# One encoder block on 8 cores: a buffer for the halo tokens of each token half

## The chip, the cores and the metric

One Trainium2 chip, 8 cores, one program on all of them. The cores 2b and 2b+1 share batch element b: of its 32 blocks of 128 tokens, one core owns the even and the other the odd ones. Cores 0 to 3 lie on die 0, cores 4 to 7 on die 1. The metric is device microseconds (us) of the slowest core.

## The reference, cut to what matters

A residual stream x of shape (4, 4096, 1024) goes through one block: projections to q, k, v, two GLU halves and two gates; causal differential attention in chunks; beside it a convolution branch; a merge by gates; a layer norm; a squared-ReLU MLP; a second layer norm. The change concerns the convolution branch alone:

```python
glu = glu + b_glu[l]
ga, gb = jnp.split(glu, 2, axis=-1)
u = ga * jax.nn.sigmoid(gb)
u = causal_depthwise_conv(u, dw_kernel[l], dw_bias[l])   # width 31: 30 tokens back
u = jax.nn.silu(layer_norm(u, conv_ln_g[l], conv_ln_b[l]))
conv = jnp.einsum('bsc,cd->bsd', u, w_pw2[l]) + b_pw2[l]
```

A core owns every other block of tokens. Since the convolution looks back 30 tokens, each owned block also needs u of the 32 tokens ahead of it, which belong to the other core's block. Both cores compute these themselves; they are the halo tokens, 16 blocks x 32 = 512 a core, and come as the input `xhT` (1024 x 512, f32).

## The kernel before, in words

The program is five instruction streams, one function each: `program_sp` (DMA queue of SyncE), `program_pool` (GpSimd, which also issues all DMAs that turn f32 into bf16), `program_pe` (TensorE), `program_act` (ScalarE) and `program_dve` (VectorE). The order on each engine is written out by hand and semaphores tie them together. `s_glu` counts finished glu groups, `s_u` those that VectorE has read out of PSUM, `d_...` are raised by 16 by each DMA that has landed.

**The first stage** (about the first 284 us) makes the convolution branch. It has 16 steps `u`. A step is one half of the owned tokens (`hf`, 1024 of 2048) and one chunk `c` of 128 of the 1024 channels; `step(u)` gives hf = u // 4 % 2 and c = 4 (u // 8) + u % 4. So steps 0 to 3 are half 0 with chunks 0 to 3, steps 4 to 7 half 1 with the same chunks, steps 8 to 11 half 0 with chunks 4 to 7, and steps 12 to 15 half 1 with these. In step u, TensorE does

- `glu(u)` (L696): three groups, t = 0 and 1 with 512 owned tokens each (32 matmuls of 128x512 for both), t = 2 with the 256 halo tokens of the half (16 matmuls of 128x256). The weights are `wgl`, four buffers, one for a chunk; the tokens are `xo_bf` and, at t = 2, the single buffer `xh_bf`.
- `conv(u - 2)` (L719): 40 matmuls of 128x128 on `U2`, with weights `Wm`/`Wn` that VectorE builds;
- `stats(u - 3)` (L735): 16 matmuls for mean and square mean.

ScalarE takes the sigmoid of each group (`sgb`, L983), VectorE multiplies into `ust` (L1190). SyncE sends `ust` out to HBM (`ud`, L377) and back in another layout (`U2`, shown as U, L382), and gathers the convolution's results (`zd`, `cm`). GpSimd squares results (`squares`, L530, the tile `ysq`).

**Halo tokens before.** `xh_bf` holds one half, so it is filled four times: in the opening run of DMAs with half 0, and again when the half changes, at u = 4, 8 and 12. These three loads stand in the loop of `program_pool` (L561 to L580), each behind a wait that the last glu group that reads the old half is done (`s_glu` 12, 24, 36). Since GpSimd runs in order, they also stand behind the two `squares` of the step before. TensorE waits for the new half at t = 2 of u = 4, 8 and 12 (L705, L706). Behind the load at u = 4 comes that of a new `wgl` chunk, which waits for `s_glu` 15.

**The opening run** on GpSimd is 11 DMA issues: wgl 0, tokens xt 0 and 1 (`xo_bf`, 512 tokens each), halo half 0, wgl 1, constants `cb` and `cm` (`dwl`), wgl 2 and 3, tokens xt 2 and 3. Then come memsets of `cst` and `invf`, for which VectorE's `tables()` (L1126) waits, ahead of its first glu work.

After this stage come the first head's projections (L817), the pointwise convolution `pw2` (L777), attention (L846, L865, L1047) with projections and gates between, and the MLP (L926, L957).

Of the kernel before, what the change touches and what calls it, by code (L numbers as in the profile page):

```python
# [8 lines left out]
BF16 = mybir.dt.bfloat16  # L9
# [6 lines left out]
KC = 8  # L16
# [109 lines left out]
def declare(nc, es):  # L126
    k = Prog()
# [25 lines left out]
    class Region:  # L153
# [40 lines left out]

    r = Region(xn_at)
    k.wgl = r.several(NG, "wgl", [128, KC, 256], BF16)
    k.xh_bf = r.put("xh_bf", [128, KC, 256], BF16)
    k.sgb = r.several(2, "sgb", [128, 512], F32)
    k.ust = r.several(2, "ust", [128, 8, 8, 20], BF16)
    k.ysq = r.several(2, "ysq", [128, 4, 128], BF16)  # L200
# [1 line left out]
    r = Region(stage)  # L202
# [5 lines left out]
    r = Region(stage)  # L208
# [7 lines left out]
    r = Region(kq_at)  # L216
# [4 lines left out]
    r = Region(late)  # L221
    k.wpw = r.put("wpw", [128, KC, D], BF16)

    r = Region(late)
# [2 lines left out]
    k.zT = r.several(2, "zT", [128, KC, 512], BF16)  # L227
    t_at = r.at
    k.t1 = r.several(NT, "t1_", [128, 512], F32)
    k.bmean = r.put("bmean", [128, 1024], F32)  # L230
    k.brstd = r.put("brstd", [128, 1024], F32)
    k.mean = r.put("mean", [128, 128], F32)
# [4 lines left out]
    r = Region(z_at)  # L237
# [4 lines left out]
    r = Region(t_at)  # L242
# [6 lines left out]
    r = Region(late)  # L249
# [16 lines left out]
    r = Region(xn_at)  # L266
# [8 lines left out]
    r = Region(stage)  # L275
# [4 lines left out]
    r = Region(ra_at)  # L280
# [5 lines left out]
    r = Region(late)  # L286
# [4 lines left out]
    r = Region(kq_at)  # L291
# [3 lines left out]
    r = Region(pt_end)  # L295
# [1 line left out]
    k.W.append(r.put("Wc", [128, 8, 512], BF16))  # L297

    k.s = {name: nc.alloc_semaphore(name) for name in (
        "d_init d_cb d_xt0 d_xt1 d_xt2 d_xt3 d_xn0 d_xn1 d_xn2 d_xn3 d_xh "  # L300
        "d_wgl0 d_wgl1 d_wgl2 d_wgl3 "
        "d_ud0 d_ud1 d_u20 d_u21 d_u22 d_zd d_cr d_wpw d_wqkv0 d_wqkv1 d_wg d_wg7 d_kq0 d_kq1 d_att d_at0 d_at1 d_at2 d_at3 d_pr d_wout d_pre "
        "d_w0 d_w1 d_w2 d_w3 d_w4 d_h1T0 d_h1T1 d_xo0 d_xo1 d_y0 d_y1 d_y2 d_y3 s_pool "
# [15 lines left out]
def phase_tokens(k, kk, hf, t):  # L319

    return k.xo_bf[:, kk, hf * 1024:(hf + 1) * 1024].rearrange("p (j q n) -> p q j n", q=8, n=16)[:, 4 * t:4 * t + 4]
# [10 lines left out]
def step(u):  # L332

    return u // 4 % 2, 4 * (u // 8) + u % 4
# [146 lines left out]
def load_wgl(k, u):  # L481

    if u >= NG:
        k.nc.gpsimd.wait_ge(k.s["s_glu"], 3 * (u + 1))
    k.nc.gpsimd.dma_start(out=k.wgl[u % NG][:, :, :].rearrange("p k n -> p (k n)"), in_=k.w_glu[u]
                          ).then_inc(k.s["d_wgl%d" % (u % NG)], 16)


def load_xt(k, tg):
    k.nc.gpsimd.dma_start(  # L490
        out=k.xo_bf[:, :, tg * 512:(tg + 1) * 512],
        in_=k.xoT[:, tg * 512:(tg + 1) * 512].rearrange("(k p) n -> p k n", p=128),
    ).then_inc(k.s["d_xt%d" % tg], 16)


def load_xh(k, hf):
    k.nc.gpsimd.dma_start(
        out=k.xh_bf[:, :, :], in_=k.xhT[:, hf * 256:(hf + 1) * 256].rearrange("(k p) n -> p k n", p=128),
    ).then_inc(k.s["d_xh"], 16)


def load_wqkv(k, h):
    hb = h % 2
    k.nc.gpsimd.dma_start(out=k.wqkv[hb][:, :, :].rearrange("p k n -> p (k n)"), in_=k.w_qkv[h]).then_inc(k.s["d_wqkv%d" % hb], 16)
# [6 lines left out]
def program_pool(k, units, slots):  # L511
    po, s, cst = k.nc.gpsimd, k.s, k.cst
# [8 lines left out]
    load_wgl(k, 3)  # L521
    load_xt(k, 2)
    load_xt(k, 3)
    po.memset(k.cst[:, 3:4], -0.5)
    for i in range(31):
        po.memset(k.invf[:, i:i + 1], float(np.float32(10000.0) ** np.float32(-(2.0 * i) / 64.0)))
# [3 lines left out]
    def squares(e):  # L530
        cut = group_cut(k, e)
        po.wait_ge(s["s_y"], e + 1)
        if e >= 2:
            po.wait_ge(s["s_stat"], e - 1)
        po.tensor_tensor(out=k.ysq[e % 2][:, :, :], in0=cut, in1=cut, op=ALU.mult).then_inc(s["s_ysq"], 1)
# [23 lines left out]
                     ).then_inc(s["d_xn%d" % tg], 16)  # L559

    for u in range(2 * KC):  # L561
        if u == 4:
            po.wait_ge(s["s_glu"], 12)
            load_xh(k, 1)
        if 4 <= u < KC:
            load_wgl(k, u)
        if u == 8:
            po.wait_ge(s["s_glu"], 24)
            load_xh(k, 0)
        if u == 12:  # L570
            po.wait_ge(s["s_glu"], 36)
            load_xh(k, 1)
        if u >= 2:
            squares(2 * u - 4)
            squares(2 * u - 3)
        if u == 12:
            load_wqkv(k, 0)
            load_wqkv(k, 1)
        if u == 14:
            load_xn(0)  # L580
# [111 lines left out]
def program_pe(k, units, slots):  # L692
    pe, s, P8 = k.nc.tensor, k.s, k.P8


    def glu(u):  # L696
        hf, c = step(u)
        pe.wait_ge(s["d_wgl%d" % (c % NG)], 16 * (c // NG + 1))
        for t in range(3):
            g = 3 * u + t  # L700
            n = 256 if t == 2 else 512
            if c == 0 and t == 0:
                pe.wait_ge(s["d_xt%d" % (2 * hf)], 16)
                pe.wait_ge(s["d_xt%d" % (2 * hf + 1)], 16)
            if u % 4 == 0 and t == 2:  # L705
                pe.wait_ge(s["d_xh"], 16 * (u // 4 + 1))  # L706
            if g >= 2:
                pe.wait_ge(s["s_u"], g - 1)
            for part in range(2):
                for kk in range(KC):  # L710
                    rhs = k.xh_bf[:, kk, :] if t == 2 else phase_tokens(k, kk, hf, t)
                    bank = P8[:, 2 * part + g % 2, 0:n]
                    if t < 2:
                        bank = bank.rearrange("p (q j n) -> p q j n", q=4, n=16)
                    mm = pe.matmul(bank, k.wgl[c % NG][:, kk, part * 128:(part + 1) * 128], rhs,  # L715
                                   start=(kk == 0), stop=(kk == KC - 1))
            mm.then_inc(s["s_glu"], 1)
# [877 lines left out]
```

## Time and profile before

| | |
|---|---|
| time, median of 3 runs | 1752.93 us (1751.58, 1752.93, 1776.3) |
| profiled execution, its own time | 1747.99 us |
| its span (core 2, the slowest) | 1746.9 us |
| span of the fastest core (1) | 1726.4 us |
| TensorE busy, core 2 | 1626.7 us (93%) |
| VectorE, ScalarE, GpSimd busy | 938.3, 762.5, 459.0 us |
| DMA moved | 175.74 MB, mean 101 GB/s |

The profile is of one execution and shows the slowest core unless a core is named. Its time is 4.94 us under the median. PE is TensorE's matmuls, PEld its weight loads, DVE VectorE, ACT ScalarE, POOL GpSimd, SP the DMA queue of SyncE. PEclk is the clock granted to TensorE as a share of 2.4 GHz.

### The profile page before, as it was taken

How to read it: one execution, taken by the hardware profiler on the slowest of the kernel's cores; microseconds unless marked ns; L12 is line 12 of the kernel's file. 1: busy time of each engine (PE TensorE's matmuls, PEld its weight loads, DVE VectorE, ACT ScalarE, POOL GpSimd, SP SyncE). 2: the span in 40 equal slices, each digit the busy share in tenths (PEclk: the TensorE clock that was granted, in tenths of full speed). 3: DMA queues.
4: the chain of work that ended last, by engine and by line, in shares of the span. 5: the costliest groups of instructions: out<-in, count | busy, mean ns of one | idle time of the engine just before them, and what ended most of it. 6: DMA issues, size and time to landing. Idle time of an engine off the chain costs nothing.

```text
span 1746.9 us, 42488 instructions; the slowest of 8 cores (1726.4 to 1746.9 us)
## 1 busy us (share of the span) xinstructions
PE 1626.7 (93%) x15467; PEld 1035.2 (59%) x15584; DVE 938.3 (54%) x2461; ACT 762.5 (44%) x942; POOL 459.0 (26%) x967
## 2 busy tenths in 40 slices
PE   4899995899999999999999999989999999999997
PEld 1566664546777777777777777766544444444443
DVE  4636343745565564755647566466545364472534
ACT  2111111366666666666666666667631121220210
POOL 2123223753343343433434333331100000000000
PEclk9877898999999999999999999999999999999999
DMA  9555378303242344423334020154456456455441
GB/s 140 108 105 121 83 139 161 64 0 65 44 90 44 54 68 67 88 35 53 69 66 88 12 40 16 20 89 144 127 191 178 165 193 181 163 176 167 171 169 72
DMA packets 156298, 175.74 MB, mean 101 GB/s; under 512 B 120256, under 2 KB 133952, under 8 KB 147264
## 3 DMA queue, kind: packets, MB, share of 16 engines
q1 hardware_dynamic: 131520, 109.34, 23.7%
q0 software_dynamic: 24576, 63.68, 19.4%
q8 instruction: 130, 2.13, 0.5%
q14 instruction: 72, 0.59, 0.1%
HBM read 181.10 MB, written 34.60 MB: 123 GB/s over the span
## 4 chain that ended last, share of the span: by engine, by line
PE 81%; DMA 6%; DVE 6%; issue 5%; ACT 1%; POOL 1%; DVEq 0%; ACTq 0%; SPq 0%; POOLq 0%
PE P L817 15%; PE P L865 13%; PE P L926 12%; PE P L957 11%; PE P L846 8%; PE P L715 6%; PE P L826 6%; PE P L777 2%; PE P L883 2%; PE P L730 2%; PE P L946 2%; DMA ud<-ust 1%; DMA xo_bf<-xoT 1%; DMA xh_bf<-xhT 1%; DMA U<-ud 1%
## 5 line engine op out<-in xcount | busy, mean ns | idle before, releaser
L1047 ACT ACTIVATE PT<-P 128x1024 bf16<-128x1024 f32 (+1 forms) x576 | 530.8, 973 | 246.3 <-PE P L846 245.1
L865 PE MATMUL P<-VX,PT 128*128 128x129 bf16 x4352 | 308.8, 221 | 13.4 <-DVE PT L1304 8.0
L865 PEld LDWEIGHTS P<-VX,PT 128*128 128x128 bf16 x4352 | 279.7, 98 | 50.1 <-issue 18.4
L817 PE MATMUL P<-wqkv,xo_bf 128*128 128x384 bf16 x1024 | 197.6, 328 | 4.3 <-DVE rb L1298 4.3
L1294 DVE CAST VX<-P 128x128 bf16<-128x128 f32 x256 | 74.3, 290 | 237.0 <-PE P L817 234.3
L846 PE MATMUL P<-KQ 64*128 64x128 bf16 x4352 | 181.8, 218 | 8.6 <-ACT PT L1047 6.0
L603 POOL TENSOR_TENSOR kq<-ra,rb 128x64 bf16<-128x64 f32 (+1 forms) x256 | 112.4, 439 | 249.9 <-DVE rb L1298 249.5
L1103 ACT ACTIVATE hr<-P 128x512 f32<-128x512 f32 x128 | 75.1, 597 | 219.7 <-PE P L926 209.3
L846 PEld LDWEIGHTS P<-KQ 64*128 64x128 bf16 x4352 | 128.0, 94 | 45.1 <-issue 12.7
L715 PE MATMUL P<-xo_bf,wgl 128*128 128x512 bf16 x512 | 130.6, 420 | 25.5 <-DMA xo_bf<-xoT 25.4
L817 PE MATMUL P<-wqkv,xn 128*128 128x256 bf16 x1024 | 143.8, 276 | 9.3 <-DVE rb L1298 5.7
L817 PEld LDWEIGHTS P<-wqkv,xo_bf 128*128 128x128 bf16 x1024 | 91.4, 98 | 67.2 <-issue 8.6
L1452 DVE TENSOR_TENSOR hidT<-hr 128x512 bf16<-128x512 f32 x128 | 86.3, 690 | 79.4 <-ACT hr L1103 79.4
L826 PE MATMUL P<-xo_bf,wg 128*128 128x512 bf16 x451 | 111.7, 383 | 13.4 <-issue 5.1
L817 PEld LDWEIGHTS P<-wqkv,xn 128*128 128x128 bf16 x1024 | 90.6, 98 | 39.9 <-issue 10.2
L604 POOL TENSOR_TENSOR kq<-rb,ra 128x64 bf16<-128x64 f32 (+1 forms) x256 | 112.6, 440 | 0.0
L715 PEld LDWEIGHTS P<-xo_bf,wgl 128*128 128x128 bf16 x512 | 53.5, 106 | 94.9 <-issue 75.5
L983 ACT ACTIVATE sgb<-P,pv 128x512 f32<-128x512 f32 (+1 forms) x48 | 29.6, 616 | 181.8 <-PE P L715 181.8
L1439 DVE SCALAR_TENSOR_TENSOR h<-h,P 128x512 f32<-128x512 f32 x32 | 20.1, 682 | 159.0 <-PE P L957 150.5
L681 POOL DMA_DIRECT2D y<-h x16 | 8.5, 533 | 362.2 <-DVE h L1364 362.2
L610 POOL TENSOR_SCALAR rs<-rs 128x1 f32<-128x1 f32 x128 | 30.4, 238 | 273.5 <-DVE junk L1319 273.4
L926 PE MATMUL P<-h1T,Wb 128*128 128x512 bf16 x437 | 97.3, 379 | 0.6
(133 smaller groups left out, 2190.3 us busy)
## 6 DMA issues: line engine op xcount, KB each, us to landing
W<-wfb SPq DMA_DIRECT2D x26, 1024.0 KB, 5.1
Wb<-wfb SPq DMA_DIRECT2D x26, 1024.0 KB, 5.3
wfb<-w_ff POOLq DMA_DIRECT2D x16, 1024.0 KB, 8.6
Wc<-wfb SPq DMA_DIRECT2D x12, 1024.0 KB, 5.0
xo<-xown POOLq DMA_DIRECT2D x16, 512.0 KB, 3.7
y<-h POOLq DMA_DIRECT2D x16, 512.0 KB, 2.9
wqkv<-w_qkv POOLq DMA_DIRECT2D x8, 768.0 KB, 9.3
ud<-ust SPq DMA_DIRECT2D x16, 320.0 KB, 5.0
```

Source lines behind the costliest of these rows:

```text
L603: po.tensor_tensor(out=QK[:, :, 0, :], in0=RA[:, cs, 0, :], in1=RB[:, cs, 1, :], op=ALU.subtract)
L604: po.tensor_tensor(out=QK[:, :, 1, :], in0=RB[:, cs, 0, :], in1=RA[:, cs, 1, :], op=ALU.add).then_inc(s["s_qk"], 1)
L715: mm = pe.matmul(bank, k.wgl[c % NG][:, kk, part * 128:(part + 1) * 128], rhs, start=(kk == 0), stop=(kk == KC - 1))
L817: mm = pe.matmul(P8[:, u.bank, c0:384], block_tokens(k, kk, u.i), k.wqkv[u.h % 2][:, kk, c0:384], start=(kk == 0), stop=(kk == KC - 1))
L826: mm = pe.matmul(P8[:, u.bank, :], wg[:, kk, part * 128:(part + 1) * 128], own_tokens(k, kk, u.i // 2), start=(kk == 0), stop=(kk == KC - 1))
L846: mm = pe.matmul(P8[:, 2 * b.buf + c, i * 128:(i + 1) * 128], KQ[64 * c:64 * c + 64, key_block(sl), :], KQ[64 * c:64 * c + 64, 3 * b.j + 1 ...
L865: mm = pe.matmul(P8[:, 4 + b.jj % 2, c * 129:(c + 1) * 129], pt[:, c, i * 128:(i + 1) * 128], k.VX[b.h % 2][:, sl, 0:129], start=(b.first ...
L926: mm = pe.matmul(P8[:, f % 4, :], k.W[q % NW][:, c, (f % 4) * 128:(f % 4 + 1) * 128], k.h1T[:, c, :], start=(c == 0), stop=(c == KC - 1))
L957: mm = pe.matmul(P8[:, 4 * hf + tbl, :], k.hidT[:, 8 * g8 + fl, tbl * 128:(tbl + 1) * 128], k.W[q % NW][:, fl, :], start=(g8 == 0 and fl = ...
L1047: ac.activation(out=k.PT[b.n % NP][:, :, 0:n], in_=P8[:, 2 * b.buf:2 * b.buf + 2, 0:n], func=AF.Exp, bias=0.0, scale=0.125).then_inc(s["s_ ...
L1103: ac.activation(out=k.hr[f % 4][:, :], in_=P8[:, f % 4, :], func=AF.Relu, bias=0.0, scale=1.0).then_inc(s["s_relu"], 1)
L1452: ve.tensor_tensor(out=k.hidT[:, f, :], in0=hr, in1=hr, op=ALU.mult).then_inc(s["s_hid"], 1)
```

## The change

The buffer `xh_bf` becomes two, `xh[0]` for half 0 and `xh[1]` for half 1, each 4 KB a partition. `xh0` stays where `xh_bf` was; `xh1` lies behind the `t1` buffers, in the place of `bmean`, a table that is written when the last glu group has been read. Each half is loaded once and has its own semaphore, `d_xh0` and `d_xh1`. The load of half 1 is issued at the end of the opening run, behind tokens xt 3. The three loads in the loop, with their waits, are gone; TensorE waits for a half at its first use only (u = 0 and u = 4).

```diff
-    k.xh_bf = r.put("xh_bf", [128, KC, 256], BF16)
+    xh0 = r.put("xh0", [128, KC, 256], BF16)
...
     k.t1 = r.several(NT, "t1_", [128, 512], F32)
+    k.xh = [xh0, Region(r.at).put("xh1", [128, KC, 256], BF16)]
     k.bmean = r.put("bmean", [128, 1024], F32)
...
 def load_xh(k, hf):
     k.nc.gpsimd.dma_start(
-        out=k.xh_bf[:, :, :], in_=k.xhT[:, hf * 256:(hf + 1) * 256].rearrange("(k p) n -> p k n", p=128),
-    ).then_inc(k.s["d_xh"], 16)
+        out=k.xh[hf][:, :, :], in_=k.xhT[:, hf * 256:(hf + 1) * 256].rearrange("(k p) n -> p k n", p=128),
+    ).then_inc(k.s["d_xh%d" % hf], 16)
...
     load_xt(k, 3)
+    load_xh(k, 1)
     po.memset(k.cst[:, 3:4], -0.5)
...
     for u in range(2 * KC):
-        if u == 4:
-            po.wait_ge(s["s_glu"], 12)
-            load_xh(k, 1)
         if 4 <= u < KC:
             load_wgl(k, u)
-        if u == 8:
-            po.wait_ge(s["s_glu"], 24)
-            load_xh(k, 0)
-        if u == 12:
-            po.wait_ge(s["s_glu"], 36)
-            load_xh(k, 1)
...
-            if u % 4 == 0 and t == 2:
-                pe.wait_ge(s["d_xh"], 16 * (u // 4 + 1))
+            if c == 0 and t == 2:
+                pe.wait_ge(s["d_xh%d" % hf], 16)
...
-                    rhs = k.xh_bf[:, kk, :] if t == 2 else phase_tokens(k, kk, hf, t)
+                    rhs = k.xh[hf][:, kk, :] if t == 2 else phase_tokens(k, kk, hf, t)
```

In the rows that follow, a number behind a name tells buffers apart: wgl_58 to wgl_61 are the four weight buffers, ysq_67 and ysq_68 the two of the squares, cq_74 and cq_75 what they square, xh_62 is `xh0` and xh_98 is `xh1`.

On GpSimd (POOL), the end of the opening run before:

```order
L485 DMA wgl_60<-w_glu 128x2048
L485 DMA wgl_61<-w_glu 128x2048
L490 DMA xo_bf<-xoT 128x8x512 x2
L524 MEMSET cst 128x1
L526 MEMSET invf 128x1 x31
L527 MEMSET invf 128x1
```

and now:

```order
L486 DMA wgl_60<-w_glu 128x2048
L486 DMA wgl_61<-w_glu 128x2048
L491 DMA xo_bf<-xoT 128x8x512 x2
L498 DMA xh_98<-xhT 128x8x256
L526 MEMSET cst 128x1
L528 MEMSET invf 128x1 x31
L529 MEMSET invf 128x1
```

One DMA issue more stands between the token loads and the memsets.

On GpSimd (POOL), the loop at u = 3 to 5 before:

```order
L535 TENSOR_TENSOR ysq_67<-cq_74 128x512 [waits s_y,s_stat]
L535 TENSOR_TENSOR ysq_68<-cq_74 128x512 [waits s_y,s_stat]
L497 DMA xh_bf<-xhT 128x8x256 [waits s_glu]
L485 DMA wgl_58<-w_glu 128x2048 [waits s_glu]
L535 TENSOR_TENSOR ysq_67<-cq_75 128x512 [waits s_y,s_stat]
L535 TENSOR_TENSOR ysq_68<-cq_75 128x512 [waits s_y,s_stat]
L485 DMA wgl_59<-w_glu 128x2048 [waits s_glu]
```

and now:

```order
L537 TENSOR_TENSOR ysq_67<-cq_74 128x512 [waits s_y,s_stat]
L537 TENSOR_TENSOR ysq_68<-cq_74 128x512 [waits s_y,s_stat]
L486 DMA wgl_58<-w_glu 128x2048 [waits s_glu]
L537 TENSOR_TENSOR ysq_67<-cq_75 128x512 [waits s_y,s_stat]
L537 TENSOR_TENSOR ysq_68<-cq_75 128x512 [waits s_y,s_stat]
L486 DMA wgl_59<-w_glu 128x2048 [waits s_glu]
```

The halo load has gone from between the squares of u = 3 and the weight load of u = 4; the other two loads go in the same way at u = 8 and u = 12.

On TensorE (PE), glu(8) and the first matmuls of conv(6) before (`waits` names the semaphores):

```order
L715 MATMUL P<-xo_bf,wgl_58 128x512 [waits d_wgl0,s_u]
L715 MATMUL P<-xo_bf,wgl_58 128x512 x15
L715 MATMUL P<-xo_bf,wgl_58 128x512 [waits s_u]
L715 MATMUL P<-xo_bf,wgl_58 128x512 x15
L715 MATMUL P<-xh_bf,wgl_58 128x256 [waits d_xh,s_u]
L715 MATMUL P<-xh_bf,wgl_58 128x256 x15
L730 MATMUL P<-U_71,Wn_91 128x128 [waits s_wm,d_u20,s_y]
```

and now:

```order
L708 MATMUL P<-xo_bf,wgl_58 128x512 [waits d_wgl0,s_u]
L708 MATMUL P<-xo_bf,wgl_58 128x512 x15
L708 MATMUL P<-xo_bf,wgl_58 128x512 [waits s_u]
L708 MATMUL P<-xo_bf,wgl_58 128x512 x15
L708 MATMUL P<-xh_62,wgl_58 128x256 [waits s_u]
L708 MATMUL P<-xh_62,wgl_58 128x256 x15
L723 MATMUL P<-U_71,Wn_91 128x128 [waits s_wm,d_u20,s_y]
```

The wait for a halo DMA is gone from the first of the halo matmuls, the wait for VectorE (`s_u`) stays; no matmul has moved.

## Rows read from the trace of the kernel before

**Rows 1.** Page, part 4: the chain that ended last, by engine.
```profile
PE 81%; DMA 6%; DVE 6%; issue 5%; ACT 1%; POOL 1%; DVEq 0%; ACTq 0%; SPq 0%; POOLq 0%
```

**Rows 2.** Cores: span and mean granted TensorE clock.
```profile
core 2: 1746.9 us, clock 0.969
...
core 5: 1738.9 us, clock 0.980
```

**Rows 3.** Timeline of PE, core 2 (start us, length us, what, [idle before <-releaser]).
```profile
76.68 8.57 PE L715 MATMUL P<-xo_bf,wgl 128*128 128x512 bf16 x32
89.38 3.57 PE L715 MATMUL P<-xh_bf,wgl 128*128 128x256 bf16 x16 [4.12 <-DMA xh_bf<-xhT]
92.75 3.42 PE L730 MATMUL P<-U,Wn 128*128 128x128 bf16 x40
...
105.44 2.27 PE L715 MATMUL P<-xh_bf,wgl 128*128 128x256 bf16 x16
107.54 2.82 PE L730 MATMUL P<-U,Wn 128*128 128x128 bf16 x40
```

**Rows 4.** Timeline of PE, core 2, the second and third reload.
```profile
151.07 2.80 PE L715 MATMUL P<-xh_bf,wgl 128*128 128x256 bf16 x16 [2.86 <-DMA xh_bf<-xhT]
153.66 3.61 PE L730 MATMUL P<-U,Wn 128*128 128x128 bf16 x40
...
210.01 2.26 PE L715 MATMUL P<-xh_bf,wgl 128*128 128x256 bf16 x16 [0.68 <-DMA xh_bf<-xhT]
```

**Rows 5.** Timeline of POOL, core 2, around the first reload.
```profile
82.96 0.94 POOL L497 DMA_DIRECT2D xh_bf<-xhT  x1
93.52 0.56 POOL L485 DMA_DIRECT2D wgl<-w_glu  x1 [9.62 <-PE P L715]
```

**Rows 6.** Timeline of PE, core 0.
```profile
89.60 3.57 PE L715 MATMUL P<-xh_bf,wgl 128*128 128x256 bf16 x16 [7.47 <-DMA xh_bf<-xhT]
...
145.94 3.39 PE L715 MATMUL P<-xh_bf,wgl 128*128 128x256 bf16 x16 [5.28 <-DMA xh_bf<-xhT]
...
160.39 1.91 PE L715 MATMUL P<-xh_bf,wgl 128*128 128x256 bf16 x16 [0.91 <-DVE ust L1190]
...
199.36 2.78 PE L715 MATMUL P<-xh_bf,wgl 128*128 128x256 bf16 x16 [2.10 <-DMA xh_bf<-xhT]
```

**Rows 7.** Timeline of DVE, core 2, ahead of the first and the second reload's wait.
```profile
82.00 0.75 DVE L1190 SCALAR_TENSOR_TENSOR ust<-P,pv,sgb 128x512 bf16<-128x512 f32 x1 [0.62 <-ACT sgb L983]
...
146.66 0.74 DVE L1190 SCALAR_TENSOR_TENSOR ust<-P,pv,sgb 128x512 bf16<-128x512 f32 x1
```

**Rows 8.** Timeline of POOL, core 2, end of the first issues.
```profile
10.58 0.17 POOL L527 MEMSET invf<- 128x1 f32 x1
```

**Rows 9.** Timeline of DVE, core 2, its first instruction.
```profile
14.01 0.18 DVE L1128 CAST posf<-posi 128x32 f32<-128x32 int32 x1 [14.01 <-DMA posi<-pos_tm]
```

**Rows 10.** Timeline of PE, core 2, first glu and first conv matmuls.
```profile
25.40 9.05 PE L715 MATMUL P<-xo_bf,wgl 128*128 128x512 bf16 x32 [25.40 <-DMA xo_bf<-xoT]
...
59.70 4.04 PE L730 MATMUL P<-U,Wm 128*128 128x128 bf16 x40 [3.97 <-DMA U<-ud]
```

**Rows 11.** Windows, core 2 (stretch, length, busy of PE, PEld, DVE, ACT, POOL; PEclk, DMA share, GB/s).
```profile
60.00:65.00 5.00, 5.00 (x45) 4.26 (x43) 4.03 (x4) 0.00 (x0) 1.35 (x2) 0.66 0.48 135
...
104.00:150.00 46.00, 44.21 (x319) 27.19 (x316) 25.44 (x23) 6.23 (x10) 13.95 (x10) 0.81 0.60 123
...
230.00:255.00 25.00, 23.89 (x211) 15.76 (x207) 10.78 (x22) 6.58 (x9) 6.16 (x7) 1.00 0.64 124
...
285.00:400.00 115.00, 98.03 (x558) 51.80 (x562) 65.34 (x139) 50.36 (x70) 68.34 (x99) 0.96 0.35 56
```

**Rows 12.** Windows, core 0, one stretch.
```profile
110.00:130.00 20.00, 19.09 (x144) 11.63 (x143) 12.05 (x10) 3.22 (x5) 5.86 (x4) 1.00 0.68 144
```

**Rows 13.** Timeline of PE, core 2, end of the stage.
```profile
274.32 4.42 PE L730 MATMUL P<-U,Wn 128*128 128x128 bf16 x40 [9.71 <-DMA U<-ud]
...
283.88 1.03 PE L817 MATMUL P<-wqkv,xn 128*128 128x256 bf16 x8 [1.97 <-DVE msq L1220]
```

More of the change, by code:

```diff
@@ L299, in declare @@
     k.s = {name: nc.alloc_semaphore(name) for name in (
-        "d_init d_cb d_xt0 d_xt1 d_xt2 d_xt3 d_xn0 d_xn1 d_xn2 d_xn3 d_xh "
+        "d_init d_cb d_xt0 d_xt1 d_xt2 d_xt3 d_xn0 d_xn1 d_xn2 d_xn3 d_xh0 d_xh1 "
         "d_wgl0 d_wgl1 d_wgl2 d_wgl3 "
```

## The prediction

> **What bounds the kernel now.** I read the page's chain first, then the cores, then the timeline of TensorE where it waits for halo tokens, and last what runs beside it. The chain is TensorE for 81% and DMA for 6% [rows 1], so a microsecond in which TensorE stands still on a DMA is paid in full, unless another wait takes it up. The time is that of core 2, the slowest, with a mean granted clock of 0.969; core 5, the slowest of those with a higher clock (0.980), is 8 us shorter [rows 2]. So the sum is made for core 2, and core 0 serves as a second reading.
>
> The waits in question are three. At u = 4 TensorE has finished its 32 token matmuls at 85.25 (76.68 + 8.57) and then stands for 4.12 us until the halo tokens are there [rows 3]. At u = 8 it stands for 2.86 us, at u = 12 for 0.68 us [rows 4]. The cause is on GpSimd: it issues the first reload only at 82.96, behind its squares, although glu work of u = 3 was over long before, and a DMA that is issued so late lands after TensorE wants it [rows 5].
>
> **The change part by part.**
>
> *The three waits.* They go whole: the half that u = 8 reads has been in place since u = 0, that of u = 4 and u = 12 since the opening run. 4.12 + 2.86 + 0.68 = 7.66 us.
>
> *What follows a wait.* A TensorE that has stood still comes back at a lower clock. The 16 halo matmuls behind the first wait take 3.57 us, without a wait 2.27; the 40 convolution matmuls behind them 3.42, without 2.82 [rows 3]: 1.30 + 0.60 = 1.90 us. Behind the second wait they take 2.80 and 3.61 [rows 4] against the same 2.27 and 2.82: 0.53 + 0.79 = 1.32 us. Behind the third (2.26) nothing is lost. Together 3.22 us. On core 0, where the undisturbed group takes 1.91 us, the one behind the first wait takes 3.57 as well [rows 6]: nearly the ratio of the two clock levels, 1.2 and 2.4 GHz.
>
> *What is late next at these places.* Each halo group also waits for VectorE to have emptied a PSUM bank, by the first product of the same step. At u = 4 that product ends at 82.75, ahead of 85.25; at u = 8 it ends at 147.40 (146.66 + 0.74), ahead of 148.21, when TensorE begins to wait (151.07 - 2.86) [rows 7]. So on core 2 nothing takes the place of the waits, though at u = 8 by 0.8 us only. On a core at full clock it does: core 0 waits 0.91 us for VectorE in a step without a reload [rows 6], and the same is to be expected at its u = 8. On core 2 I take 0, at most 0.9 us.
>
> *GpSimd in the loop.* Three issues of 0.94 us go [rows 5]. They cost nothing before but lateness: behind the first, GpSimd stands 9.62 us for the glu group that frees the next weight buffer, and that wait now begins earlier and ends with TensorE's step. Nothing is moved past another queue, and SyncE's list is unchanged. Value 0.
>
> *GpSimd in the opening run.* One issue more, 0.94 us, ahead of the memsets. They end at 10.75, and VectorE, which needs them, starts only at 14.01, when the positions have landed [rows 8, 9]. The issue puts them at 11.7; 2.3 us of cover are left. Value 0. If that cover were gone, the issue would cost its 0.94 us.
>
> *The transfer in the opening run.* 512 KB (0.524 MB) more are in flight behind the last tokens. They stand last in their queue, so the token transfers don't move. But the small transfers `ust` -> `ud` -> `U` of u = 0 and 1 share the 16 engines with them, and the first convolution already waits 3.97 us for U, until 59.70 [rows 10]. Between 60 and 65 us the DMA share is down to 0.48 at 135 GB/s [rows 11], so the old run is ending there, and the new transfer falls mostly behind 60. Bounds: 0, and 0.524 MB / 135 GB/s = 3.9 us, if the wait for U grows by all of it. I take 0, since U of u = 0 lands when the run is all but over; the U of u = 1 is wanted a whole glu step later. The new tokens themselves are wanted at 85.25, some 20 us after they land. The Trainium skill (DMA: Bandwidth & Descriptors, Queues, rings and completion order) says that an engine takes packets from its queues in turn; by that a load of U gets its share however long the other queue is, and the sum would be the one with 0.
>
> *Memory.* `xh1` shares its place with a table written after the last glu group. No wait is added for it.
>
> Sum on core 2: 7.66 + 3.22 = 10.88 us. On its own execution: 1747.99 - 10.88 = 1737.1. The runs shown have their median 4.94 us above the profiled execution; carried over, 1742.0 us. That is 0.6% less. Everything behind the stage starts from TensorE, VectorE and GpSimd as they finish it, and I find no transfer there that begins at a fixed moment, so the gain should be handed on to the end.
>
> **The rivals.**
>
> *B, the opening burst takes part of it back.* Price 3.9 us as above, 1745.9. For it speaks that U is waited for at all at 59.70; against it, the low DMA share from 60 on.
>
> *C, core 2 isn't held at the lower clock.* From 104 to 150 us core 2 is granted 0.81 of 2.4 GHz [rows 11], core 0 in 110 to 130 the whole of it [rows 12]. At full clock the waits are longer: on core 0 7.47 + 5.28 + 2.10 = 14.85 us, the groups behind them lose 1.66 + 1.48 + 0.87 = 4.01 against 1.91, and 0.91 comes back at VectorE [rows 6]: 17.95. Taken off core 5's span that is 1721.0, with the 1.09 us around the span and the 4.94 us 1727.0. For it: the same program is granted both clocks. Against: core 2 held the lower one for over 100 us, and denser work is no reason for a higher grant.
>
> *D, the lower clock stays longer: slower than before.* This is the one mechanism that could overturn the sign. With the waits gone, all cores are busier at once in the first stage. On core 2 the clock was back at 1.00 from 230 us on [rows 11]. Had it stayed at 0.81, the 23.89 us of matmuls from 230 to 255 would take 5.6 us more, and the 98.03 us from 285 to 400, at 0.96 now, 18.2 us more. Together 23.8, less 10.9: 12.9 us above before, 1765.8. It outweighs the gain from 46 us of matmuls on (10.88 / (1/0.81 - 1)). For it: the lower grant exists in this very trace. Against: the clock came back while TensorE was as busy as before, and it isn't tied to these waits in any row.
> The Trainium skill (TensorE: Matmul & The Clock Gate, Part 1: The HAM clock gate) has a rule that speaks against the change: a current limit takes a whole die to 13/16 once three of its cores run dense matmuls, and holds it while the load lasts. The value is that of core 2, but core 0 on the same die had 1.00 meanwhile, and it ended in the midst of the load. By the rule's letter D would be the result.
>
> *E, the later waits for U take it all.* At the end of the stage TensorE waits 9.71 us for U at 274.32 [rows 13]. If that transfer ended at a moment of its own, nothing would be left, and the time stayed 1752.9. Against: what it carries is made by the glu group of u = 15, which comes earlier with TensorE, as do the token loads that it shares the engines with, since their release is counted in glu groups.
>
> *F, GpSimd is held at its twelfth DMA issue,* as if descriptors had room for eleven, until the first tokens have landed at 25.40 [rows 10]. VectorE's tables would start there and not at 14.01 [rows 9]: 11.4 us later at most, which eats the gain: 1753.5. Against: the memsets behind the eleven issues end at 10.75 [rows 8], so none of these was held.
>
> **How the numbers follow.** Forecast 62%, with a range of its own of 1738 to 1747; B 10%, C 8%, D 8%, E 8%, F 4%. The time is that of the forecast, 1742.0. The range reaches down to 1733, halfway towards C from the forecast, and up to 1756, past E and F; it leaves out C and D, 16%. A change of 2% is 35 us, about what a measurement of this kernel can tell from no change: faster would be under 1717.9, slower over 1788. No case reaches either; 2% each are left for what I don't see, and 96% for within 2%.
>
> **What would show it right or wrong.** Right: no row of TensorE's waits names halo tokens after u = 0; the 16 halo matmuls of u = 4 begin with the end of the 32 before them and take 1.91 or 2.27 us; the first projection starts near 273 where it was at 283.88 [rows 13], and on cores at full clock the gain is larger, 15 to 20 us. The wait for U at 59.70 stays near 4 us (B: near 8); VectorE still starts at 14.0 (F: near 25); the last wait for U stays below 10 (E: near 20). Wrong would be a granted clock of 0.81 past 250 us (D) or of 1.00 on every core in 104 to 150 us (C), and a halo wait that now names VectorE for more than 1 us on core 2.

## The result and the profile after

| | before | after |
|---|---|---|
| median of 5 runs | 1754.56 us | 1737.88 us |
| profiled execution, its own time | 1747.99 us | 1737.88 us |
| slowest core and its span | core 2, 1746.9 us | core 3, 1736.8 us |
| mean span of the 8 cores | 1735.5 us | 1717.7 us |
| mean start of the first projection | 268.9 us | 254.6 us |
| mean start of the first scores | 383.1 us | 368.2 us |

The ratio of comparable runs is 0.9905, with a 95% interval of 0.9883 to 0.9926: faster by 0.95%, within 2%. Ratios here and below leave out disturbed runs, here 1776.3 us of before and 1892.55 us of after, the latter with all four cores of die 0 at a mean clock of 0.87. Forecast were 1742.0 us and a gain of 10.9 us. Between the two profiled executions the gain is 10.1 us, between the two medians 16.7.

The page's chain of after says that TensorE took over nearly what the DMAs gave up, 81% to 84% against 6% to 4% [rows 1]:

```profile
PE 84%; DVE 6%; DMA 4%; issue 4%; ACT 1%; POOL 0%; DVEq 0%; ACTq 0%; POOLq 0%; SPq 0%
```

Cores of after, span and mean granted clock. Against [rows 2], core 2 has lost 17.7 us and core 5 30.2, but core 3, which was at 1741.8 us before, has lost only 5.0 and is now the slowest:

```profile
core 0: 1716.1 us, clock 0.988
...
core 2: 1729.2 us, clock 0.969
core 3: 1736.8 us, clock 0.968
...
core 5: 1708.7 us, clock 0.989
```

The timeline of PE on core 2, after (start us, length us, what, and in brackets the idle time before it and its releaser). It has the rows that answer to [rows 10], [rows 3], [rows 4] and [rows 13]:

```profile
24.59 8.65 PE L708 MATMUL P<-xo_bf,wgl 128*128 128x512 bf16 x32 [24.59 <-DMA xo_bf<-xoT]
...
59.32 3.67 PE L723 MATMUL P<-U,Wm 128*128 128x128 bf16 x40 [4.87 <-DMA U<-ud]
...
75.56 8.57 PE L708 MATMUL P<-xo_bf,wgl 128*128 128x512 bf16 x32
83.96 2.27 PE L708 MATMUL P<-xh,wgl 128*128 128x256 bf16 x16
86.06 2.82 PE L723 MATMUL P<-U,Wn 128*128 128x128 bf16 x40
...
140.76 2.28 PE L708 MATMUL P<-xh,wgl 128*128 128x256 bf16 x16
142.86 2.82 PE L723 MATMUL P<-U,Wn 128*128 128x128 bf16 x40
...
197.56 2.28 PE L708 MATMUL P<-xh,wgl 128*128 128x256 bf16 x16
...
257.84 4.42 PE L723 MATMUL P<-U,Wn 128*128 128x128 bf16 x40 [8.15 <-DMA U<-ud]
...
267.89 1.86 PE L810 MATMUL P<-wqkv,xn 128*128 128x256 bf16 x8 [2.06 <-DVE msq L1213]
```

No halo group has a bracket any more, and the groups have the lengths that an undisturbed group had before. Read one after the other, the rows give the gain on core 2 step by step. At the start of the token matmuls of u = 4 it is 76.68 - 75.56 = 1.12 us: TensorE began 0.81 us earlier, and the first wait for U grew by 0.9 while other pieces shrank. None of that was forecast. At the end of the convolution group of that step it is (92.75 + 3.42) - (86.06 + 2.82) = 7.29, behind the same group at u = 8 (153.66 + 3.61) - (142.86 + 2.82) = 11.59, and behind the halo group of u = 12 (210.01 + 2.26) - (197.56 + 2.28) = 12.43. So the three places gave 6.17, 4.30 and 0.84 us, 11.3 together, where 6.02, 4.18 and 0.68 were forecast. At the first projection it is 283.88 - 267.89 = 15.99: another 3.6 us came with the last two waits for U, of which one was left. Before, the last but one took 3.08 us beside the 9.71 of [rows 13]; now the one row above has 8.15.

Cores at full clock did as was forecast for them too. Timeline of PE on core 0, after, at u = 4, 7, 8 and 9 of its steps:

```profile
83.56 1.91 PE L708 MATMUL P<-xh,wgl 128*128 128x256 bf16 x16
...
120.29 1.91 PE L708 MATMUL P<-xh,wgl 128*128 128x256 bf16 x16 [0.91 <-DVE ust L1183]
133.24 1.91 PE L708 MATMUL P<-xh,wgl 128*128 128x256 bf16 x16 [0.91 <-DVE ust L1183]
146.19 1.91 PE L708 MATMUL P<-xh,wgl 128*128 128x256 bf16 x16 [0.90 <-DVE ust L1183]
```

The row at 133.24 is u = 8. VectorE holds it for 0.91 us, as it held the step at 160.39 before [rows 6]; this wait was hidden behind that for the halo tokens.

GpSimd's and VectorE's first instructions on core 3, after (timelines of POOL and DVE):

```profile
9.65 0.93 POOL L498 DMA_DIRECT2D xh<-xhT  x1
...
11.43 0.17 POOL L529 MEMSET invf<- 128x1 f32 x1
```

```profile
14.35 0.18 DVE L1121 CAST posf<-posi 128x32 f32<-128x32 int32 x1 [14.35 <-DMA posi<-pos_tm]
```

The twelfth issue isn't held, the memsets end at 11.60 as forecast (11.7), and on this core VectorE still starts with the positions. The cover differs by core, though: core 2 has its positions at 11.94 in this execution, only 0.3 us behind the memsets, and on cores 1, 4 and 6 it is gone, so that the memset releases VectorE at 11.71 to 11.75. DVE on core 1, its first instruction and its first product:

```profile
11.75 0.18 DVE L1121 CAST posf<-posi 128x32 f32<-128x32 int32 x1 [11.75 <-POOL invf L529]
...
31.84 0.75 DVE L1183 SCALAR_TENSOR_TENSOR ust<-P,pv,sgb 128x512 bf16<-128x512 f32 x1 [4.43 <-ACT sgb L976]
```

There VectorE stands idle for 4.43 us ahead of that product, so a start later by a few tenths costs nothing.

The clock, core 3 after (windows: stretch, length, busy of PE, PEld, DVE, ACT, POOL, then PEclk, DMA share, GB/s):

```profile
104.00:150.00 46.00, 46.00 (x358) 29.70 (x356) 27.46 (x27) 5.56 (x9) 13.68 (x11) 0.81 0.51 119
230.00:255.00 25.00, 21.97 (x271) 17.71 (x269) 12.90 (x27) 7.24 (x9) 7.89 (x8) 0.99 0.80 147
```

The pair of cores 2 and 3 is held at 0.81 in the first stretch, as before [rows 11]. In the second, core 3 has 0.99 and core 2, which waits more there, 0.95. TensorE of core 3 is busy for all of 104 to 150 where it had been busy for 41.97 us before.

### The profile page after: what moved, and what is told of

It is laid out like the page before. It is cut to its first block, busy times and chain, and to the rows that moved or that the text cites. A ratio compares the mean times of both kernels' runs of the same rounds, so it can differ in the third digit from the quotient of the medians.

```text
span 1736.8 us, 42598 instructions; the slowest of 8 cores (1708.7 to 1736.8 us)
## 1 busy us (share of the span) xinstructions
PE 1639.9 (94%) x15584; PEld 1035.4 (60%) x15584; DVE 938.2 (54%) x2461; ACT 763.4 (44%) x942; POOL 456.8 (26%) x965
## 4 chain that ended last, share of the span: by engine, by line
PE 84%; DVE 6%; DMA 4%; issue 4%; ACT 1%; POOL 0%; DVEq 0%; ACTq 0%; POOLq 0%; SPq 0%
PE P L810 15%; PE P L919 13%; PE P L858 13%; PE P L950 11%; PE P L708 8%; PE P L839 8%; PE P L819 6%; PE P L770 3%; PE P L876 2%; PE P L723 2%; PE P L939 2%; DMA U<-ud 1%; DMA xo_bf<-xoT 1%; ACT PT L1040 1%; DMA ud<-ust 1%
## 5 line engine op out<-in xcount | busy, mean ns | idle before, releaser
L819 PE MATMUL P<-xo_bf,wg 128*128 128x512 bf16 x512 | 124.4, 382 | 5.7 <-DMA wg<-w_gate 4.8
```

The costliest lines, as they stand in the source:

```text
L819: mm = pe.matmul(P8[:, u.bank, :], wg[:, kk, part * 128:(part + 1) * 128], own_tokens(k, kk, u.i // 2), start=(kk == 0), stop=(kk == KC - 1))
```

## The experiments

Three questions were open: which of the removed waits pays; whether it is the second buffer that pays or merely the earlier issue; and whether the load added to the opening run costs anything. A fourth came from the profile: can the last wait for U be had as well? In the profiled executions of the experiments no core was held at the lower clock (a mean of 0.980 to 0.99 on every core of every profile below), so all cores show the long waits of [rows 6]. "After" with no addition is the changed kernel. A ratio is that to the kernel before on the same chip, 1741.75 to 1745.71 us. The start of the first scores is a mean over 8 cores, from the timelines of PE; it lies ahead of attention, whose length (first to last scores) was 850.1 to 856.2 us in all these kernels without any order that I could find. So small effects are read from the start of the scores, and the ratio is their check. The start comes from one execution each: the same kernel has 363.8 in again and 365.0 in again_2, so a difference of about 1 us says nothing.

| run | ratio to before (95%) | halo waits of a core, us | first scores, us |
|---|---|---|---|
| before_again | 0.9998 (0.9977 to 1.0019) | 9.65 to 16.49, mean 12.9 | 380.6 |
| again | 0.9878 (0.9853 to 0.9903) | none | 363.8 |
| again_2 | 0.9883 (0.9856 to 0.9910) | none | 365.0 |
| first_late | 0.9924 (0.9902 to 0.9946) | 5.67 to 8.40 at u = 4 | 373.1 |
| later_late | 0.9956 (0.9938 to 0.9973) | 4.19 to 5.18 at u = 8, 0 to 2.82 at u = 12 | 373.0 |
| one_buffer_early | 0.9922 (0.9905 to 0.9940) | 0 to 0.62 at u = 4, 2.90 to 5.22 at u = 8 | 369.2 |
| one_buffer_first | 0.9884 (0.9861 to 0.9907) | 0 to 0.26 at u = 4, 0 to 3.18 at u = 8 | 365.3 |
| behind_burst | 0.9885 (0.9864 to 0.9905) | none | 364.0 |
| burst_x3 | 0.9899 (0.9857 to 0.9941) | none | 364.8 |
| tail_held | 0.9939 (0.9919 to 0.9960) | none | 373.9 |
| bulk_behind_zd | 0.9929 (0.9900 to 0.9957) | none | 371.6 |
| both_held | 0.9904 (0.9879 to 0.9930) | none | 367.1 |

### Both kernels again

No edit: before_again is the kernel before, again and again_2 the changed one.

> The kernel before, for a trace on a chip where no pair of cores is held at the lower clock for long (spans within 20 us of one another, every mean clock near 0.985). Theory 1: its halo waits are those of a core at full clock (13 to 15 us in three, plus about 4 us of matmuls at the lower clock behind them, less 1 at VectorE), so 17 to 20 us to the changed kernel on the same chip. Rival (a gain elsewhere): halo waits of 8 us or less and the rest in the waits for U or behind the stage. Ratio to before 1.000.

> The changed kernel, timed once more against the one before. Theory 1 (the three waits and the matmuls at the lower clock behind them, 10.9 us on a core held near 0.81 and up to 18 us on a core at full clock; the 16.7 us between the medians hold about 6 us of chance, since each execution has another pair of cores at the lower clock): ratio 0.992 to 0.995. Rival (a further gain of some 4 to 6 us that the prediction left out, in the waits for U at the end of the stage): ratio 0.989 to 0.991 again.

> The changed kernel once more, for the size of the gain on a second set of runs. Theory 1 (18 to 21 us where no pair of cores is held at the lower clock, about 11 to 17 where one is): ratio 0.987 to 0.990 without such a pair, 0.989 to 0.994 with one.

The kernel before against itself gives 0.9998, so an interval of some 0.2% either way is what these comparisons can do. The changed kernel gives 0.9878 (two comparable runs) and 0.9883 (five): 1.2%, or 20 to 21 us, where the profile shows no core held, against 0.95% where it shows a pair. The intervals overlap, so that difference isn't shown by the ratios alone. 0.9878 lies outside what was expected of again, by its theory as by its rival. again_2 came out as expected; before_again had halo waits of 12.9 us on average where 13 to 15 were expected. The scores start 380.6 - 363.8 = 16.8 us earlier; the rest of the gain in the spans lies in attention's unordered part (856.2 against 852.5). The timeline of PE, core 0 of before_again:

```profile
90.84 3.57 PE L715 MATMUL P<-xh_bf,wgl 128*128 128x256 bf16 x16 [7.72 <-DMA xh_bf<-xhT]
...
149.21 3.57 PE L715 MATMUL P<-xh_bf,wgl 128*128 128x256 bf16 x16 [7.47 <-DMA xh_bf<-xhT]
...
202.31 1.91 PE L715 MATMUL P<-xh_bf,wgl 128*128 128x256 bf16 x16 [1.30 <-DMA xh_bf<-xhT]
```

The wait at u = 8 is 7.47 us here and was 5.28 on core 0 of the first profile [rows 6]: it varies by two microseconds between executions of one kernel.

### Which wait pays

first_late puts back the reload of u = 4 alone, later_late those of u = 8 and 12:

```diff
 # first_late: after, with
-    load_xh(k, 1)          # opening run
+        if u == 4:
+            po.wait_ge(s["s_glu"], 12)
+            load_xh(k, 1)
```

```diff
 # later_late: after, with
+        if u == 8:
+            po.wait_ge(s["s_glu"], 24)
+            load_xh(k, 0)
+        if u == 12:
+            po.wait_ge(s["s_glu"], 36)
+            load_xh(k, 1)
...
+            if u % 4 == 0 and t == 2:
+                pe.wait_ge(s["d_xh%d" % hf], 16 * (u // 8 + 1))
```

> Two buffers, but half 1 is loaded in the loop at u = 4, as before; the reloads at u = 8 and 12 stay away. Theory 1 (each wait has its own price): the wait at u = 4 is back with 4 to 7.5 us and 1.9 to 2.3 us behind it at the lower clock, so 6 to 10 us slower than the changed kernel (ratio to before 0.994 to 0.998); no halo wait at u = 8 and 12. Rival (time won at one place is given back at the next, so only the number of loads counts): at most 3 us slower than the changed kernel.

> The changed kernel with the reloads of u = 8 and u = 12 put back (each fills its own buffer with the same data again, behind GpSimd's squares, and TensorE waits for it); half 1 still comes early. The complement of the run that put back the first alone (which was 0.5% slower than the changed kernel). Theory 1 (prices add up): waits of 4.5 to 5.3 us at u = 8 and 0.9 to 2.7 at u = 12, with 1 to 3 us behind them: 6 to 10 us slower than the changed kernel. Rival (the later waits are filled by the waits for U at the end of the stage): 0 to 3 us slower.

Timelines of PE, core 0, of first_late, then of later_late:

```profile
92.52 3.16 PE L710 MATMUL P<-xh,wgl 128*128 128x256 bf16 x16 [8.40 <-DMA xh<-xhT]
105.66 1.91 PE L710 MATMUL P<-xh,wgl 128*128 128x256 bf16 x16
```

```profile
138.12 3.57 PE L714 MATMUL P<-xh,wgl 128*128 128x256 bf16 x16 [4.77 <-DMA xh<-xhT]
...
192.65 1.91 PE L714 MATMUL P<-xh,wgl 128*128 128x256 bf16 x16 [2.03 <-DMA xh<-xhT]
```

Each wait comes back with its load, and at its own step only. In the start of the scores the two cost 9.3 and 9.2 us, together 18.5, where the whole change is 16.8; in ratios 0.46% and 0.78%, together 1.24% where the whole is 1.22%. So the waits add up, and none is taken up by a later one. The ratio of first_late, 0.9924, lies below the expected 0.994 to 0.998, since the changed kernel itself was faster than thought; against that kernel it lost 8 us, within the expected 6 to 10. later_late lost 13.6, more than its 6 to 10: 9.2 us of it lie ahead of the scores, some 3 in attention's scatter (855.9 against 852.5), and the rest within the interval.

### The buffer or the issue?

The prediction put the cause on GpSimd: the reload stands behind the squares of the step before. Its rival is the single buffer itself: the old half is read until the end of step u - 1, a load can't begin before that, and 8.57 us of token matmuls are too short to hide it. one_buffer_early keeps the one buffer of before and its three reloads, and moves their issue ahead of the squares:

```diff
 # one_buffer_early: before, in the loop of program_pool
-        if u == 4: ...     # likewise 8 and 12
         if 4 <= u < KC:
             load_wgl(k, u)
+        if u == 3:
+            po.wait_ge(s["s_glu"], 12)
+            load_xh(k, 1)
+        if u == 7:
+            po.wait_ge(s["s_glu"], 24)
+            load_xh(k, 0)
+        if u == 11:
+            po.wait_ge(s["s_glu"], 36)
+            load_xh(k, 1)
```

one_buffer_first is the same with the loads of u = 3 and 7 ahead of `load_wgl`.

> The kernel before, with its one buffer and four loads, but each reload is issued ahead of GpSimd's squares of the step before (u = 3, 7, 11), at once when the last reader is done. Theory 1 (the waits came from the place of the issue behind the squares): the load of u = 4 is issued near 73.5 and lands near 80, ahead of its need at 84 to 85: no halo wait at u = 4, and the time within 2 us of the changed kernel. Rival (the single buffer itself costs: a load can't land in one step's owned groups of 7.1 to 8.6 us): waits of 2 to 5 us stay at all three places, and half of the gain or less is seen.

> The one buffer again with early reloads, but at u = 7 the halo tokens are issued ahead of the weights wgl 7, not behind them. In the run with the weights first, waits of 3 to 5 us stayed at u = 8 and only there (the load was issued at 120.8 and came at 133, behind 512 KB of weights). Theory (it was the load ahead of it in the queue): the load lands in 6 to 8 us, near 128, ahead of its need at 129.5; no halo wait over 1 us anywhere, and the time within 2 us of the changed kernel (ratio to before 0.987 to 0.990). Rival (one buffer leaves too little time at u = 8 whatever stands ahead): a wait of 2 us or more stays.

Timeline of POOL, core 0 of one_buffer_early, around the first two reloads (before_again issued its first at 82.77 and its second at 139.10):

```profile
71.58 0.94 POOL L497 DMA_DIRECT2D xh_bf<-xhT  x1 [7.22 <-PE P L715]
...
120.19 0.59 POOL L485 DMA_DIRECT2D wgl<-w_glu  x1 [5.94 <-PE P L715]
120.78 0.90 POOL L497 DMA_DIRECT2D xh_bf<-xhT  x1
```

and its PE, core 0:

```profile
81.00 1.91 PE L715 MATMUL P<-xh_bf,wgl 128*128 128x256 bf16 x16
...
133.18 3.47 PE L715 MATMUL P<-xh_bf,wgl 128*128 128x256 bf16 x16 [3.40 <-DMA xh_bf<-xhT]
```

The first reload, issued 11 us earlier, is in time (0.30 and 0.62 us are left on cores 3 and 4). The second still isn't, since the same glu group frees the weight buffer, and the weights went first. By its ratio this kernel is 7.7 us behind the changed one, where within 2 had been expected. With the order turned round, in one_buffer_first (POOL, then PE, core 0):

```profile
122.36 0.96 POOL L497 DMA_DIRECT2D xh_bf<-xhT  x1 [5.96 <-PE P L715]
123.32 0.55 POOL L485 DMA_DIRECT2D wgl<-w_glu  x1
```

```profile
133.34 1.91 PE L715 MATMUL P<-xh_bf,wgl 128*128 128x256 bf16 x16 [1.40 <-DMA xh_bf<-xhT]
```

That leaves 0 to 3.18 us at u = 8, at most 0.26 elsewhere, and a ratio of 0.9884: the same as the changed kernel's. The theory had no wait over 1 us; five cores have one, and two have the 2 us or more of its rival. Still the loads in another order on GpSimd, with no memory spent, bring what the second buffer brings. The late issue was the cause; the single buffer costs 0 to 3 us at one step, and saves the load in the opening run. Nor is it the traffic that pays: this kernel still moves the halo tokens four times, where the changed one moves them twice.

### What the opening load costs

behind_burst issues the load of half 1 at u = 2, behind the first squares; burst_x3 adds two more loads of the same 512 KB to the opening run, into spare space, and TensorE waits for them at u = 8:

```diff
 # behind_burst: after, with
-    load_xh(k, 1)          # opening run
+        if u == 2:
+            load_xh(k, 1)
 # burst_x3: after, behind load_xh(k, 1)
+    for i in range(2):
+        po.dma_start(out=k.spare[i][:, :, :], in_=k.xhT[...]).then_inc(s["d_sp%d" % i], 16)
```

> The changed kernel, but half 1 is loaded behind GpSimd's first squares (at u = 2, near 66 us) instead of at the end of the opening run. Theory 1 with rival B of the prediction (the opening transfer lengthens the first wait for U, by 1 us on average over the cores in the changed kernel): the first wait for U goes back from 4 to 6 us to 3.5 to 5, the load lands by 74, no halo wait at u = 4, 0 to 2 us faster than the changed kernel. Rival (the first wait for U differs by chance only): no change in it; times equal within 1 us.

> The changed kernel with two more loads of 512 KB at the end of the opening run, into spare space (the same halo tokens, read by nothing; TensorE waits for them at u = 8 only). If the opening transfer costs the first wait for U (rival B): that wait grows by 1 to 4 us over the changed kernel, and so may that of u = 1. If it doesn't: the wait stays at 4 to 6 us. The memsets end some 2 us later (near 13.5), still ahead of 14.0, so VectorE starts as before.

The first wait for U, as a mean over the cores, was about 4.3 us in before_again, 4.84 in behind_burst, 5.55 in again (5.4 in again_2) and 6.02 in burst_x3 (there 4.12 to 8.61 by core). One load in the opening run adds some 0.7 us to it by behind_burst. All profiles together say 1.0: the mean is 4.91 to 5.85 us in the seven that have one such load (after, again, again_2, later_late and the three of the next section) and 3.95 to 4.84 in the six that have none. Two more add 0.5 by burst_x3. So a load costs 0.2 to 1.0 us of this wait, against the 3.9 of rival B; burst_x3 came out between what was expected with rival B (1 us or more over the changed kernel) and without. The start of the scores (364.0, 363.8 and 364.8 in burst_x3) and the ratios don't tell either from the changed kernel. The Trainium skill (DMA: Bandwidth & Descriptors, Queues, rings and completion order) has it that an engine takes packets from its queues in turn. These waits agree: the load of U is slowed a little by a longer queue beside it, and isn't put behind it. On core 3 of burst_x3 it has landed by 58.80, and the engines are still at a share of 1.20 in the five microseconds from 60 on (PE, then windows):

```profile
58.80 4.42 PE L730 MATMUL P<-U,Wm 128*128 128x128 bf16 x40 [5.84 <-DMA U<-ud]
```

```profile
60.00:65.00 5.00, 5.00 (x39) 3.90 (x37) 1.38 (x2) 0.00 (x0) 1.87 (x2) 0.63 1.20 150
```

burst_x3 also uses up the cover of VectorE's start. POOL and DVE on its core 0:

```profile
10.52 1.81 POOL L528 DMA_DIRECT2D spare<-xhT  x2
...
13.15 0.19 POOL L533 MEMSET invf<- 128x1 f32 x1
```

```profile
13.44 0.18 DVE L1128 CAST posf<-posi 128x32 f32<-128x32 int32 x1 [13.44 <-POOL invf L533]
```

The releaser is the memset here, at 13.44 to 13.46 on four cores, where the changed kernel had it at 11.7 to 11.8 on the cores whose positions came early. Fourteen issues in a row weren't held either.

### Can the last wait for U be had?

The changed kernel ends the stage with a wait for U of 6.3 to 9.9 us on the cores of again, 6.5 to 12.5 on those of again_2. GpSimd issues xn 1, w_pw2, xn 2 and xn 3 at that time. tail_held issues xn 1 only when the U of u = 15 has landed; bulk_behind_zd keeps xn 1 and issues the other three behind the last gather `zd`; both_held does both.

```diff
 # tail_held: after, ahead of the load of xn 1 (before: squares 28 to 31 behind it)
+    squares(28)
+    squares(29)
+    po.wait_ge(s["d_u20"], 96)
 # bulk_behind_zd: after, w_pw2 and xn 3 into the loop of the rotations (i = 2, i = 1), and
+    po.wait_ge(s["d_zd"], 128)
     load_xn(k, 2)
```

> The changed kernel, but the second load of other tokens (xn 1) is issued only when U of u = 15 has landed, and not before. Theory (the last wait for U, 8 to 11 us, is made by the token loads xn 0 and 1 that share the engines with the transfers of SyncE): the last wait for U shrinks by 3 to 6 us, and the time with it. Rival (it is made by xn 0 and by SyncE's own order, which sends the gather first): 0 to 2 us. A loss, if xn 1 then comes too late for the projection of block 8: a new wait of TensorE for xn.

> The changed kernel, but the three last bulk loads of the stage (xn 2, xn 3 and w_pw2) are issued only when the last gather has left for HBM (zd), instead of at the last convolution. Theory (VectorE's first rotation waits for that gather, and bulk loads slow it from 5 to 30 us): the waits for VectorE in the first projections shrink from 4 to 6 us to under 2, 2 to 5 us faster than the changed kernel. Rival: the loads then come too late for the projection of blocks 16 and 24 or for pw2, and TensorE waits there: equal or slower.

> As the one with the three bulk loads behind the last gather, and xn 1 behind U of u = 15 as well. Theory: the last wait for U is 2 to 6 us (as when xn 1 alone was held), and the gather is no longer slowed, so both gains are kept: 4 to 9 us faster than the changed kernel, ratio to before 0.983 to 0.986. Rival: xn 1 still meets the gather, which stays slow (over 10 us): no faster than the changed kernel.

tail_held, the timelines of PE, SP and DVE on core 3:

```profile
234.25 4.39 PE L726 MATMUL P<-U,Wn 128*128 128x128 bf16 x40 [5.31 <-DMA U<-ud]
...
243.78 1.03 PE L813 MATMUL P<-wqkv,xn 128*128 128x256 bf16 x8 [1.97 <-DVE msq L1216]
...
270.45 1.87 PE L813 MATMUL P<-wqkv,xn 128*128 128x256 bf16 x8 [24.34 <-DVE rb L1294]
```

```profile
239.51 0.36 SPq L391 DMA_DIRECT2D zd<-cq  x1
268.84 0.36 SPq L396 DMA_DIRECT2D cm<-zd  x1
```

```profile
269.01 0.69 DVE L1242 TENSOR_TENSOR t<-t,brstd 128x512 f32<-128x512 f32 x1 [18.88 <-DMA zd<-cq]
```

The wait for U did shrink, to 2.3 to 6.8 us on seven cores (core 1 kept 12.3), and the first projection began earlier, at 245.1 us on average against 249.9. But the last gather now takes 268.84 - 239.51 = 29.3 us here, 16.5 to 28.5 on the others, and 3.9 in again (242.60 to 246.53 on core 3). Only xn 1 (1 MB) stands elsewhere against the gather: it is issued 4.9 us ahead of it, and not 17.7 us as in again. w_pw2, xn 2 and xn 3 (4 MB) come 1.7 to 2.7 us behind it, in again 2.1 to 3.1. So I take it that xn 1 delays the gather until the other three are beside it too. VectorE waits for it ahead of its first rotation, and TensorE for VectorE, 24.34 us here and 9 to 22 on the others. The ratio went from 0.9878 to 0.9939.

bulk_behind_zd leaves the wait for U (9.6 to 13.8 us, if anything longer) and was to shorten the wait behind it. That one is unchanged, 3.7 to 5.9 us against 3.6 to 5.7 in again, so the bulk loads were not its cause, and what is its cause stays open. The loads now meet the transposes of q and k instead: a wait of 2.5 to 5.8 us near 291 to 300 us that the changed kernel doesn't have. both_held brings the wait for U to 1.56 to 6.20 us, and pays for it further on: with xn 1 alone beside it the gather takes 7.9 to 10.2 us, the first wait for VectorE grows to 3.9 to 8.6, and a second one of up to 6.1 follows near 285 to 296 us. Its PE and POOL on core 0:

```profile
247.20 1.86 PE L816 MATMUL P<-wqkv,xn 128*128 128x256 bf16 x8 [1.98 <-DVE msq L1219]
255.54 1.87 PE L816 MATMUL P<-wqkv,xn 128*128 128x256 bf16 x8 [3.92 <-DVE rb L1297]
...
291.24 1.87 PE L816 MATMUL P<-wqkv,xn 128*128 128x256 bf16 x8 [5.14 <-DVE rb L1297]
```

```profile
289.90 0.32 POOL L598 TENSOR_TENSOR kq<-ra,rb 128x64 bf16<-128x64 f32 x1 [8.30 <-DMA KQ<-kq]
```

None of the three beats the changed kernel, though a gain was expected of each. The bulk of loads costs some wait wherever it stands, and where the kernel has it costs least of the places tried.

## Why the prediction came out as it did

*The three waits: right.* 7.66 us of waits were to go and did. No halo wait is left on any core, and one_buffer_early and one_buffer_first bear out the cause that was named, the place of the issue on GpSimd; at u = 8 an early issue was enough only ahead of the weights.

*What follows a wait: right.* 3.22 us were forecast for the slower matmuls; with the waits it comes to 11.3 measured on core 2 against 10.88.

*What is late next: right.* VectorE took nothing on core 2 and 0.91 us at u = 8 on core 0.

*GpSimd, and the memory of `xh1`: right at 0.* F didn't happen: 12 issues weren't held here, nor 14 in burst_x3. The cover of 2.3 us was read from one core; on core 2 of the profile after it was 0.3, and on three cores it was gone. That cost nothing, because VectorE had idle time ahead of its first product, not because the cover held.

*The opening load: nearly 0, but not for the reason given.* Rival B's mechanism exists at a quarter of its price or less. The mistake in 3.9 us was to let the load of U wait for all of the added bytes. And the added transfer doesn't fall mostly behind 60 us, as the prediction had it. Windows of core 3, 55 to 60 us, of before_again, then of again:

```profile
55.00:60.00 5.00, 1.84 (x18) 1.87 (x19) 5.00 (x3) 0.00 (x0) 0.00 (x0) 0.71 0.51 118
55.00:60.00 5.00, 0.86 (x9) 0.89 (x10) 4.89 (x4) 0.00 (x0) 0.00 (x0) 0.83 1.14 204
```

Between 60 and 65 us the two move 136 and 160 GB/s. So the transfer does lie beside the load of U, and costs it little.

*The last waits for U, taken as they were: off.* On core 2 two waits became one, and 3.6 us more were gained by the first projection; it started at 267.89 where 273 was forecast. Since these waits end with a DMA that shares the engines with token loads, they move by microseconds with the moment at which the two meet. In this execution they happened to help, which is luck. E, which had them take everything, is refuted by every core.

*D: not seen.* Core 3 had 0.99 in 230 to 255 us, after a stretch in which TensorE had been busier than before (all of 104 to 150 us, against 41.97). The Trainium skill (TensorE: Matmul & The Clock Gate, Part 1: The HAM clock gate) lets a current limit take a whole die as long as the load lasts; in these two profiles, core 0 of that die had 1.00 before [rows 12], cores 0 and 1 had 1.00 in 104 to 150 us of after with TensorE busy for 43.28 of 46 us on each, and the lower clock ended under load. Here the trace decides against the rule.

*From a core to the kernel: the step that was mis-sized.* The sum was made for core 2 and carried to the median by adding 4.94 us. Two things in that were wrong in size. First, which core is slowest isn't fixed: in the profile after, core 3, the other held core, began its first matmuls at 25.72 where it had begun at 22.87, and lost 2.85 us of its gain by that. In other runs of after, the pair at 0.968 to 0.972 was 2 and 3, or 6 and 7, or both, and the slowest core was always in one. Second, before's profiled execution was the fastest of its six, so that its distance to the median is a scatter of before alone, and doesn't carry over: after's profiled execution is its median. 10.1 us between the profiles and 16.7 between the medians differ by that 6.57 us (1754.56 - 1747.99). That core 2 gained 17.7 us and not 10.9 is for 16.0 of it in the stage, as above: 11.3 from the forecast mechanism, 1.1 ahead of it and 3.6 behind it; the last 1.7 aren't traced to a place. So it is chance that the profiled executions lie 10.1 us apart, close to the forecast: core 2, for which the sum was made, gained 17.7, and core 3, with 5.0, took its place.

*C, as a case, did not occur there, but its size was about right on the other chips.* It priced a core that isn't held at 17.95 us; 20 to 21 were measured, of which 16.8 stand at the first scores. Its three waits were taken as 14.85 us, where the cores of before_again had 12.9 on average.

The range held the time, and the time was 4.1 us below the forecast.

What stays open: why attention's length scatters by 6 us between kernels whose attention is the same, and what ends the 4 us wait behind the first projections. That no other order of the opening run would be better wasn't tried.

## What to carry to other kernels

Where a load lands late, read its issuer's program order before giving it a buffer: here the load stood behind 2 us of squares whose inputs came late, and moving the loads gave the whole 1.2%. Price a wait on each kind of core that the cores view shows, with the matmuls behind it that run at the lower clock, and carry a sum over to the median only from several executions. Bulk loads moved away from one small transfer meet the next one; name it before moving them.

## What the runs showed of the hardware

- The lower clock of 0.81 was on a pair of cores, 2 and 3, in the profiled executions, and not on the die: cores 0 and 1 had 1.00 in the same stretch of the profile after. It ended while TensorE was busy: in the profile after, core 3's halo group takes 2.27 us at 228.59 and 1.91 at 240.91, with no wait between. Other executions of the same kernel had 6 and 7 at a mean of 0.97; in the experiments no profiled execution had such a pair.
- A halo group behind a wait of 4 us or more took 2.94 to 3.57 us where 1.91 is usual, a ratio of up to 1.87, near that of 2.4 and 1.2 GHz; behind waits of 0.9 to 2.1 us it took 1.91, once 2.78; between 2.1 and 4 us anything from 1.91 to 3.57. So a wait costs up to 1.7 us more than its length in that group alone.
- One gather of 512 KB (`zd`) took 3.9 to 4.4 us in again, 7.9 to 10.2 with a load of 1 MB beside it (both_held), and 16.5 to 29.3 when 4 MB more followed before it was done (tail_held), while 0.5 MB more in a queue beside a load of U added 0.2 to 1.0 us. The cases differ in the size of the bulk and in its moment, so which of the two matters isn't shown.
